# Even places of an expert's list on the lower partitions, odd places on the upper, instead of filled from the first partition on

### What does this kernel compute?

```python
h = _rmsnorm(x, norm2_g[l])
# _hier_moe: the best of 4 groups, and in it the best 2 of 8 experts
pg = softmax(ht @ rg_w + rg_b);           g_val, g_idx = top_k(pg, 1)
le = einsum('td,ode->toe', ht, re_w) + re_b   # only the chosen group's row
pe = softmax(le);                         e_val, e_idx = top_k(pe, 2)
coef = one_hot(e_idx) * g_val * e_val / sum(e_val)
for o in range(4):
    hid = silu(ht @ w_gate[o]) * (ht @ w_up[o])      # 1024 -> 256, per expert
    out = out + (hid * c_o) @ w_down[o]              # 256 -> 1024
x = rmsnorm(x + out, final_g)
```

### Which lines change?

A constant `slot` replaces `row` where the one-hot of a token's slot is made. Partition q now holds place 16·(q mod 8) + 2·(q mod 64 div 8) + q div 64 of the list: places 0 to 15 go to partitions 0, 64, 8, 72, 16, 80 and so on, which are sixteen partitions eight apart, and places 16 to 31 to the partitions after these. In a tile that two experts share, the expert of the first half gets the even places (partitions 0 to 63) and that of the second half the odd ones (64 to 127), through a place number of 2q - 128 or 2q - 127. This takes three more small VectorE operations for the lists and one more on `adj`. What is gathered, computed and added is the same.

```diff
         "row": np.broadcast_to(q, (P, P)),
+        "slot": np.broadcast_to(16 * (q % 8) + 2 * (q % 64 // 8) + q // 64, (P, P)),
...
-            chain.note(V.tensor_tensor(row_hot[:, :, at], bc(ch["pos"][:, :, at], P, 3), bc(bc(m["row"], t1 - t0, 1), 2, 1),
+            chain.note(V.tensor_tensor(row_hot[:, :, at], bc(ch["pos"][:, :, at], P, 3), bc(bc(m["slot"], t1 - t0, 1), 2, 1),
                                        ALU.is_equal))
...
-                    V.tensor_tensor(row_hot[:, n:n + 4], bc(c[name][:, n:n + 4], P, 2), bc(m["row"], 4, 1), ALU.is_equal
+                    V.tensor_tensor(row_hot[:, n:n + 4], bc(c[name][:, n:n + 4], P, 2), bc(m["slot"], 4, 1), ALU.is_equal
                                     ).then_inc(hot_ready, 1)
...
                 ts(by_half(cap), paired[:], -P / 2, ALU.mult, float(P), ALU.add)
-                ts(by_half(adj)[:, 0], paired[:, 0], -P / 2, ALU.mult)
+                for h in range(2):
+                    ts(by_half(adj)[:, h], paired[:, h], float(h - P), ALU.mult)
...
                 stt(c["row"], c["m"], -float(P), c["q"], ALU.mult, ALU.add)
-                tt(c["adj"], c["adj"], c["main"], ALU.mult)
-                tt(c["row"], c["row"], c["adj"], ALU.add)
+                ts(c["t"], c["adj"], -0.5, ALU.is_lt)
+                tt(c["t"], c["t"], c["q"], ALU.mult)
+                tt(c["t"], c["t"], c["adj"], ALU.add)
+                tt(c["t"], c["t"], c["main"], ALU.mult)
+                tt(c["row"], c["row"], c["t"], ALU.add)
```

### What did one profiled run look like?

How to read it: one execution, slowest core, us unless ns; L and a number is a source line. 1 busy time by engine, 2 the same in 40 slices (tenths; PEclk the granted TensorE clock), 3 DMA queues, 4 the chain that set the end, 5 groups by cost and what they waited for, 6 DMA issues and landing times. The chain is left out here.

```text
span 1111.4 us, 13469 instructions
## 1 busy us (share of the span) xinstructions
PE 1002.5 (90%) x5091; PEld 585.9 (53%) x5091; DVE 498.2 (45%) x1221; ACT 279.2 (25%) x630; POOL 163.7 (15%) x152
## 2 busy tenths in 40 slices
PE   6999999974799989999999999996999988888963
PEld 4434777764555456767667455564454433333421
DVE  3477660059725456766665224274632111111135
ACT  3200011030122377656565011020001100000161
POOL 4000000025301131200110000011211211111222
PEclk9999999986899999999999999996999989899987
DMA  9201020032400091000000242546899999999864
GB/s 253 98 6 39 1 76 1 1 40 79 85 12 1 1 236 75 2 1 2 1 1 1 76 145 102 208 175 235 299 294 356 372 393 397 395 375 396 302 240 163
DMA packets 53922, 164.89 MB, mean 148 GB/s; under 512 B 24634, under 2 KB 26746, under 8 KB 41496
## 3 DMA queue, kind: packets, MB, share of 16 engines
q1 hardware_dynamic: 45184, 144.42, 35.9%
q0 software_dynamic: 8672, 19.61, 6.6%
HBM read 146.36 MB, written 26.29 MB: 155 GB/s over the span
## 5 line engine op out<-in xcount | busy, mean ns | idle before, releaser
L1935 PE MATMUL banks<-shared,wout 128*64 128x512 f32 (+1 forms) x416 | 153.3, 640 | 17.3 <-issue 15.0
L1543 PE MATMUL banks<-wout,shared 128*128 128x512 f32 x256 | 112.7, 594 | 0.5 <-PEq L1206 0.5
L368 PE MATMUL banks<-x,wout 128*128 128x512 f32 x256 | 112.0, 594 | 1.1 <-DVE x L409 1.1
L1935 PEld LDWEIGHTS banks<-shared,wout 128*64 128x64 f32 (+1 forms) x416 | 57.9, 174 | 88.5 <-issue 88.2
L1254 ACT ACTIVATE shared<-shared,low 128x640 f32<-128x640 f32 (+7 forms) x128 | 92.9, 729 | 2.6 <-DVE low L1341 2.1
L1983 DVE SCALAR_TENSOR_TENSOR mix_bt<-mix_bt,slot_coef,banks 128x256 f32<-128x256 f32 x24 | 11.5, 481 | 173.6 <-ACT mix_bt L1963 173.6
L1304 PE MATMUL banks<-consts,shared 128*128 128x128 f32 x528 | 77.8, 282 | 4.4 <-ACT shared L1254 3.6
L368 PEld LDWEIGHTS banks<-x,wout 128*128 128x128 f32 x256 | 47.8, 190 | 60.2 <-issue 58.1
L1304 PEld LDWEIGHTS banks<-consts,shared 128*128 128x128 f32 x528 | 56.0, 140 | 43.8 <-issue 38.2
L1543 PEld LDWEIGHTS banks<-wout,shared 128*128 128x128 f32 x256 | 47.6, 190 | 55.2 <-issue 55.2
L1957 PE MATMUL banks<-shared,hidt 128*64 128x512 f32 (+1 forms) x208 | 72.5, 596 | 1.2 <-DVE wout L2000 1.2
(11 more groups left out here) (358 smaller groups left out, 1287.7 us busy)
## 6 DMA issues: line engine op xcount, KB each, us to landing
shared<-in_exp_w_down SPq DMA_DIRECT2D x26, 1024.0 KB, 18.2
shared<-in_exp_w_gate SPq DMA_DIRECT2D x26, 1024.0 KB, 14.0
shared<-in_exp_w_up SPq DMA_DIRECT2D x26, 1024.0 KB, 24.5
x<-in_exp_w_gate SPq DMA_DIRECT2D x6, 1024.0 KB, 14.5
x<-in_exp_w_up SPq DMA_DIRECT2D x6, 1024.0 KB, 22.1
x<-in_exp_w_down SPq DMA_DIRECT2D x6, 1024.0 KB, 21.5
shared<-in_x SPq DMA_DIRECT2D x8, 512.0 KB, 7.9
wout<-in_w_in SPq DMA_DIRECT2D x2, 2048.0 KB, 8.6
```

What stands on the lines that cost most here:

```text
L368: ins = nc.tensor.matmul(bank[:], slot[:, c, c0:c0 + P], ht[:, c, half * 512:half * 512 + 512], **flags)
L1543: ins = nc.tensor.matmul(psum[n % 4], src[:, i * P:i * P + P], m["wout"][:, k, half * 512:half * 512 + 512], start=k == 0, stop=k == KD - 1)
L1935: ins = nc.tensor.matmul(psum[2 + p][rows].rearrange("p (a f) -> p a f", a=2), xt[:, p, k, rows], wgu[b][:, :, k], start=k == 0, stop=k == ...
```

### How long did it take before?

| | |
|---|---|
| median of 3 runs | 1113.54 us |
| profiled execution, its own time | 1113.31 us |
| span in its trace | 1111.4 us |
| granted TensorE clock over the span | 0.952 |
| PE / DVE / ACT / POOL busy | 1002.5 / 498.2 / 279.2 / 163.7 us |
| DMA packets, bytes | 53922, 164.89 MB |
| of these under 512 B | 24634 |

### What happened to the run time?

Run time stayed within half a per cent, up by 0.44%.

| | before | after |
|---|---|---|
| median, 19 runs each | 1113.49 us | 1117.90 us |
| ratio after / before | | 1.0044 (95%: 1.0036 to 1.0052) |
| span of the profiled execution | 1111.4 us | 1116.5 us |
| PE idle before L1935 (L1936 after), five times: the waits for weights | 18.4 us | 21.2 us |
| last adding scatter: issue, and time to landing | 1043.50, 10.00 us | 1048.07, 10.28 us |

The change costs 0.44%. It was forecast to gain 1.1%.

The account below looks back on a forecast made before the run. TensorE's passes, waiting for weights, were taken to set the end from 763 us. Gains of 8 us (late weights), 2.5 us (last scatter) and 1.5 us (first gather, last puts) make 1113.5 - 12 = 1101.5 us, range 1088 to 1112.

Parts of the forecast that it names:

- some 27 us hang on late weights: TensorE's passes from 763 us: five waits for weights, 18.5 us, plus 8.4 us in slower L1935 groups behind the first four.
- Rows are fixed to engines by position: Indirect DMA of the listed rows: tokens from the first partition on load low engines; weight loads needing all sixteen end slowest.
- By blocks of neighbouring partitions: The assumed map of list rows to DMA engines, read from the last puts and the end of the last scatter.
- The share of 0.53 in the last puts: DMA share while the last puts of about half-filled lists run alone, taken as a sign of the engine map.
- Spreading evens that out, 12 us: Spreading tokens over the partitions evens the load on the DMA engines; all terms together gain 12 us.
- 8 us for late weights: At TensorE's waits and the groups behind them, only about a third of the 27 us was expected back.
- 4 us for the first gather, the last scatter and the last puts: Last scatter lands 2.5 us earlier; first gather and last puts together gain 1.5 us.
- the caution: Mean DMA share already 1.02 and 0.99 shows little idle capacity, so only about a third of 27 us returns.
- The added VectorE operations cost nothing: The small added VectorE operations lie beside TensorE's passes and were priced at nothing.
- The way to the other side: Engines take partitions q modulo 16, new filling lands on few: late weights double, +18.5 us, 1132 us; slower had 0.10.

### Why was the prediction wrong?

The main cause of the outcome: the change spreads the tokens by a wrong map of partitions to DMA engines. An engine serves two runs of four partitions 32 apart, and not eight neighbours. Sixteen places eight partitions apart therefore fall on only eight engines, so every list fills eight of them first, and over all lists the fullest carries 191 rows where it carried 184. With the slot constant rewritten for the right map and nothing else touched, the fullest carries 145, and the kernel took 1104.1 us, and the kernel before, run beside it, 1112.9 us: 0.9921 where the change measured 1.0044.

- "TensorE's passes set the end, and some 27 us hang on late weights." Right. TensorE waits five times, and the matmul groups behind the waits are long because the clock falls to 0.50. The five waits went from 18.5 to 21.2 us and the groups from 43.5 to 46.4 us, 5.6 us where the spans differ by 5.1. With the right map waits and groups were 13.5 and 41.4 us, which is 7.1 of the 10.3 us between those spans. Each sum is of one execution, and good to some 2 us.
- "Rows are fixed to engines by position, half-filled lists load some engines more, and a weight load ends with the slowest." Right. With the change eight of the sixteen landings of a weight load came over 8 us after the other eight (means of 19 loads). A filling that fills two engines first and spreads the rest evenly left the last two landings 5 us behind, and took 1116.4 us against 1112.3 us, though the other fourteen engines had as few rows as under the even spreading.
- "By blocks of neighbouring partitions." This is the step that failed. The share of 0.53 in the last puts was the evidence, but it says only that about half of the engines work. Both maps give eight engines for a list of 64 on the first partitions, so the row could not tell them apart. The packets of one put of 73 rows could: two engines with four rows and then empty slots, which no block of eight leaves.
- "Spreading evens that out, 12 us." It did not happen in this kernel, which spread nothing. With the right map the same idea gained 8.7 us. Of the terms, 8 us for late weights came near (7.1 us), and so did 4 us for the first gather, the last scatter and the last puts: what follows the last pass became 2.8 us shorter, and the first gather 0.4 us, in a pair of executions that lie 10.3 us apart where the medians lie 8.7. The mean DMA share, on which the caution rested, tells little: from 890 to 1040 us it was 1.01 before, 0.99 after the change and 1.02 with the right map.
- "The added VectorE operations cost nothing." Right. Alone, on the old filling, they gave 1113.45 us against 1112.88 us, an interval that holds 1.
- The way to the other side was of the right kind, another map under which the new filling lands on few engines, but it named partitions in turn, q modulo 16, and priced it at 1132 us. That supposed an even start. In a tile of one expert the old filling too filled eight engines first (fullest over all lists 184 rows, and 191 with the new one), and the loss was small, 4.4 us.

Estimate of that size: a row costs its engine 0.159 us when gathered or put, and 0.327 us (median packet) when added, 0.486 us together. Seven rows more are 3.4 us, against 4.4 us measured. Thirty-nine fewer are 19 us, of which 8.7 us came back: four of the five waits, 13.5 us, stayed, and what else holds them was not tried. Not shown is how much of the step from before to the change is the fullest engine, and how much that eight engines and not one are near it: two engines at 192 rows gave 1.0039, and six at 192, when the engines are filled one after another, 1.0055, and their intervals overlap. Not shown either is whether it matters which engines are full: two of them, 0 and 8 by the map, were among the fullest in every filling that cost time.

### What carries over to other kernels?

Where rows are moved by lists with empty slots, the DMA engines do not share the work by themselves: count the rows on each engine over all lists, by its map, before and after. The fullest engines count most, since every wide load that runs beside waits for the last of them: two full ones out of sixteen took the whole gain away. Read the map from a row of the trace that tells the candidates apart (a list of 73, not one of 64), because a filling made for the wrong map can look like a spreading and be none.

### What did the runs show of the hardware?

- The engine map of an indirect DMA, as far as a put of 73 rows and the landings of the weights show it: two runs of four partitions. The even spreading by it moved the last put at 410 GB/s and a share of 1.01; the changed filling, even by blocks of eight, at 205 to 222 GB/s and 0.50 to 0.59.
- A load of 1 MB over all sixteen engines ends with the slowest: with eight engines filled by list rows, eight of its landings came over 8 us after the others; with two filled, the last two came 5 us after.
- TensorE's granted clock fell to 0.50 at four of the five waits of 3 to 4.5 us before, and a group of 7.1 us at 1.00 then took 8.6 to 9.8 us.
- An empty slot costs its engine 7 to 9 ns, a row put or gathered 159 ns, a row added 327 ns.
- A mean DMA share of 1.02 does not say that the engines are evenly loaded: at 1.02 the even filling moved 409 GB/s in one stretch and 385 in another, and the kernel before 395. What shows an uneven load is a stretch where one indirect DMA runs alone.
